# Four more places for split weight tiles in a streaming encoder layer, filled twelve tiles ahead

**Profiler page.** The page is one execution under the profiler, slowest core; times in us unless marked ns, Lnnn a source line. Parts: engine busy times, 40 slices in busy tenths (PEclk is TensorE's granted clock), DMA queues, the critical chain, the costliest instruction groups (busy, mean ns, idle before and its releaser), DMA issues.

```text
span 360.6 us, 8723 instructions; the slowest of 8 cores (357.0 to 360.6 us)
## 1 busy us (share of the span) xinstructions
PE 328.9 (91%) x3743; PEld 297.1 (82%) x3743; DVE 259.0 (72%) x349; ACT 218.6 (61%) x361; POOL 11.4 (3%) x17
## 2 busy tenths in 40 slices
PE   0999999998999999999999997896989999949992
PEld 0898887797877868898898896896979999949992
DVE  1699499878562345988566979719289999998714
ACT  3697435596434438785757867122388888888810
POOL 0000000012011102100000000000000000000000
PEclk9999999999999999999989999898999999969997
DMA  6992739489211246718998362479949999998001
GB/s 144 312 331 93 224 70 70 107 254 304 69 17 43 81 139 233 251 45 263 288 345 332 118 221 73 121 238 274 330 153 282 333 334 332 339 306 296 2 2 62
DMA packets 21870, 70.59 MB, mean 196 GB/s; under 512 B 2656, under 2 KB 5248, under 8 KB 21832
## 3 DMA queue, kind: packets, MB, share of 16 engines
q1 hardware_dynamic: 21832, 70.03, 63.6%
HBM read 68.24 MB, written 1.79 MB: 194 GB/s over the span
## 4 chain that ended last, share of the span: by engine, by line
PE 60%; DVE 27%; ACT 6%; issue 4%; DMA 2%; SPq 0%; ACTq 0%; DVEq 0%
DVE w L1228 15%; PE bank L912 11%; PE bank L953 7%; PE bank L962 6%; PE bank L915 6%; PE bank L838 4%; PE bank L1167 4%; PE bank L1113 4%; PE bank L1049 3%; PE bank L843 2%; DMA w_raw<-in_w_stream 2%; DVE x L1301 2%; PE bank L1069 2%; PE bank L1155 2%; PE bank L1184 2%
## 5 line engine op out<-in xcount | busy, mean ns | idle before, releaser
L1228 DVE SCALAR_TENSOR_TENSOR w<-w_raw,w 128x1024 f16<-128x1024 f32 x104 | 125.0, 1218 | 15.5 <-ACT w L546 15.5
L546 ACT ACTIVATE w<-w_raw 128x1024 f16<-128x1024 f32 x104 | 105.5, 1046 | 2.1 <-PE bank L915 1.6
L912 PE MATMUL bank<-xn,w 128*128 128x132 f16 x1024 | 70.0, 221 | 1.1 <-ACT w L546 1.1
L912 PEld LDWEIGHTS bank<-xn,w 128*128 128x128 f16 x1024 | 61.8, 97 | 4.7 <-issue 4.6
L915 PE MATMUL bank<-xn,w 128*128 128x132 f16 x512 | 40.9, 222 | 0.3
L915 PEld LDWEIGHTS bank<-xn,w 128*128 128x128 f16 x512 | 32.3, 97 | 0.9 <-DVE w L1228 0.8
L912 PE MATMUL bank<-act,w 128*128 128x132 f16 x352 | 25.5, 226 | 4.7 <-DVE act L1542 4.7
L912 PEld LDWEIGHTS bank<-act,w 128*128 128x128 f16 x352 | 22.5, 100 | 5.2 <-DVE act L1542 5.1
L953 PE MATMUL bank<-w,x 128*128 128x256 f16 (+1 forms) x216 | 24.5, 273 | 1.0 <-DVE w L1228 1.0
L891 PE MATMUL bank<-w,x 128*128 128x256 f16 (+1 forms) x216 | 25.4, 273 | 0.0
L1406 DVE TENSOR_TENSOR_SCAN fail<-fail 128x1024 f32<-128x1024 f32 x8 | 18.3, 2288 | 8.3 <-ACT fail L705 8.3
(11 more groups left out here) (204 smaller groups left out, 531.0 us busy)
## 6 DMA issues: line engine op xcount, KB each, us to landing
w_raw<-in_w_stream SPq DMA_DIRECT2D x114, 512.0 KB, 8.6
x_raw<-in_x_list SPq DMA_DIRECT2D x8, 528.0 KB, 10.0
bias<-rel_scratch SPq DMA_DIRECT2D x1, 1024.0 KB, 17.1
out_kb<-k_near SPq DMA_DIRECT2D x1, 576.0 KB, 5.2
own<-in_x_own SPq DMA_DIRECT2D x1, 528.0 KB, 4.8
w_raw<-in_w_stream SPq DMA_DIRECT2D x4, 128.0 KB, 8.6
w_raw<-in_w_stream SPq DMA_DIRECT2D x2, 256.0 KB, 9.8
ckb<-in_cache_kb SPq DMA_DIRECT2D x1, 512.0 KB, 6.0
```

Of the source, the lines that this page charges most:

```text
L546: act.activation(w16[:, w_place(i), 0, :, :], w_raw[raw_place(i)][:, :, :], ACT.Copy, scale=W_LIFT).then_inc(w_hi_done, 1)
L912: pe.matmul(acc_of(s), w16[:, place, 0, s, :], x[:, m, k_of(s), :], start=first_of(s) and m == 0, stop=False)
L1228: dve.scalar_tensor_tensor(w16[:, w_place(i), 1, :, :], w_raw[raw_place(i)][:, :, :], W_LIFT, w16[:, w_place(i), 0, :, :], ALU.mult, ALU.s ...
```

**Old kernel.**

- time, median of 3 runs: 362.47 us (361.39 to 368.26)
- the profiled execution's own time: 362.34 us
- its span, slowest core (core 4): 360.6 us (cores 357.0 to 360.6)
- PE / DVE / ACT busy: 91% / 72% / 61%
- `split_lo`, L1228, x104: 125.0 us busy, 1218 ns each
- `split_hi`, L546, x104: 105.5 us busy, 1046 ns each
- chain that ended last: PE 60%, DVE 27% (L1228 alone 15%), ACT 6%
- mean granted TensorE clock of core 4: 0.971

**Computes.**

```python
D_MODEL, SEQ, DEC_SEQ, D_FF = 1024, 1024, 32, 2816
qa, ka, va, qb, kb, vb, ga, gb = mixer_inputs(rms_norm(x, norm_mix_pre), w_in)
oa = swa(qa, ka, va, sink, table)          # branch A, window of 128 keys
ob = sb_attend(qb, kb, vb)                 # branch B, stick-breaking attention
mix = (sigmoid(ga) * (oa @ w_branch_a) + sigmoid(gb) * (ob @ w_branch_b)) @ w_out
x = x + rms_norm(mix, norm_mix_post)
gate, up = split(rms_norm(x, norm_ffn_pre) @ w_gate_up)
x = x + rms_norm((silu(gate) * up) @ w_down, norm_ffn_post)
```

**Change tried.** Four places of 4 KB per partition are added, in memory that the sample caches, the stored near keys and branch-B queries held; ScalarE waits for the end of the heads (`pv_done`) and of the stores (`near_stored`) ahead of the first split into each. Tiles from split number 40 (`T_GU + 2`) on go round 12 places, and `AHEAD` is 12. `W_PLACES` stays 8, and so do the 17 raw places, the load order, and the numbers of splits among the heads.

```diff
-AHEAD = 8
+AHEAD = 12
...
 def w_place(i):
     i = split_no(i)
+    if i >= 40:
+        return (8, 9, 10, 11, 2, 0, 1, 3, 4, 5, 6, 7)[(i - 40) % 12]
     return i % 8 if i < 16 else (2, 0, 1, 3, 4, 5, 6, 7)[i % 8]
...
+        w_more = [at(f"w_more{n}", [P, 2, 8, P], offset, F16) for n, offset in
+                  enumerate((SUMS_AT + 2 * piece, SUMS_AT + 3 * piece, SUMS_AT + 4 * piece, V_AT + 31104))]
...
+        def w_half(i, half):
+            place = w_place(i)
+            return w16[:, place, half, :, :] if place < W_PLACES else w_more[place - W_PLACES][:, half, :, :]
...
                 prev = place_before(i)
                 if prev is not None:
                     act.wait_ge(*used_at(prev))
+                elif w_place(i) >= W_PLACES:
+                    act.wait_ge(pv_done, N_ITEMS)
+                    act.wait_ge(near_stored, 48)
                 elif w_place(i) >= 6:
                     act.wait_ge(rel_stored, 16)
                 act.wait_ge(w_loaded[raw_place(i)], 16 * raw_count(i))
-                act.activation(w16[:, w_place(i), 0, :, :], w_raw[raw_place(i)][:, :, :], ACT.Copy, scale=W_LIFT).then_inc(w_hi_done, 1)
+                act.activation(w_half(i, 0), w_raw[raw_place(i)][:, :, :], ACT.Copy, scale=W_LIFT).then_inc(w_hi_done, 1)
```

More of the change, by code:

```diff
@@ L903, in own_tile @@
             def own_tile(i, x, k_of, first_of, last_of, acc_of, wait_x=None, done=None, run=8, wait_rest=None):
-                place = w_place(i)
+                hi, lo = w_half(i, 0), w_half(i, 1)
                 pe.wait_ge(w_hi_done, split_no(i) + 1)
@@ L911, in own_tile @@
                         for m in range(1 if wait_rest else 2):
-                            pe.matmul(acc_of(s), w16[:, place, 0, s, :], x[:, m, k_of(s), :], start=first_of(s) and m == 0, stop=False)
+                            pe.matmul(acc_of(s), hi[:, s, :], x[:, m, k_of(s), :], start=first_of(s) and m == 0, stop=False)
                     pe.wait_ge(w_lo_done, split_no(i) + 1)
                     for s in range(at_, at_ + run):
-                        last = pe.matmul(acc_of(s), w16[:, place, 1, s, :], x[:, 0, k_of(s), :], start=False, stop=last_of(s) and not wait_rest)
+                        last = pe.matmul(acc_of(s), lo[:, s, :], x[:, 0, k_of(s), :], start=False, stop=last_of(s) and not wait_rest)
                         if done and s < 7:
@@ L919, in own_tile @@
                         wait_rest(s)
-                        last = pe.matmul(acc_of(s), w16[:, place, 0, s, :], x[:, 1, k_of(s), :], start=False, stop=last_of(s))
+                        last = pe.matmul(acc_of(s), hi[:, s, :], x[:, 1, k_of(s), :], start=False, stop=last_of(s))
                 last.then_inc(used, 1)
@@ L987, in branch_half @@
                     for s in range(4 * half, 4 * half + 4):
-                        pe.matmul(acc(e, half), w16[:, w_place(i), m, s, :], o16[:, 0, s, :], start=(m == 0 and s % 4 == 0), stop=False)
+                        pe.matmul(acc(e, half), w_half(i, m)[:, s, :], o16[:, 0, s, :], start=(m == 0 and s % 4 == 0), stop=False)
                 if j == 0:
@@ L991, in branch_half @@
                 for s in range(4 * half, 4 * half + 4):
-                    last = pe.matmul(acc(e, half), w16[:, w_place(i), 0, s, :], o16[:, 1, s, :], start=False, stop=(s % 4 == 3))
+                    last = pe.matmul(acc(e, half), w_half(i, 0)[:, s, :], o16[:, 1, s, :], start=False, stop=(s % 4 == 3))
                 if half:
@@ L1183, in _ @@
                         for half in range(2):
-                            pe.matmul(acc(E_GU + f, n), w16[:, w_place(T_GU + 2 * f + n), half, k, :], xn[:, 0, k, :],
+                            pe.matmul(acc(E_GU + f, n), w_half(T_GU + 2 * f + n, half)[:, k, :], xn[:, 0, k, :],
                                       start=(k == 0 and half == 0 and n == 0), stop=False, skip_group_check=True)
@@ L1188, in _ @@
                     pe.wait_ge(h_split, k // 2 + 1)
-                    last = pe.matmul(acc(E_GU + f, n), w16[:, w_place(T_GU + 2 * f + n), 0, k, :], xn[:, 1, k, :],
+                    last = pe.matmul(acc(E_GU + f, n), w_half(T_GU + 2 * f + n, 0)[:, k, :], xn[:, 1, k, :],
                                      start=False, stop=(k == KT - 1), skip_group_check=True)
@@ L1227, in split_lo @@
                 dve.wait_ge(w_hi_done, split_no(i) + 1)
-                dve.scalar_tensor_tensor(w16[:, w_place(i), 1, :, :], w_raw[raw_place(i)][:, :, :], W_LIFT, w16[:, w_place(i), 0, :, :],
+                dve.scalar_tensor_tensor(w_half(i, 1), w_raw[raw_place(i)][:, :, :], W_LIFT, w_half(i, 0),
                                          ALU.mult, ALU.subtract).then_inc(w_lo_done, 1)
```

**Effect.** New time over old: 1.0228, so slower.

| | before | after |
|---|---|---|
| median of 4 runs | 365.37 us (361.39 to 385.12) | 384.08 us (370.31 to 398.18) |
| undisturbed runs | 361.39 to 362.47 us | 370.31 us, and 370.05 us in a fifth run |
| ratio | | 1.0228 (95%: 1.016 to 1.0295) |
| profiled execution's own time | 362.34 us | 370.31 us |
| mean span of the 8 cores in it | 358.6 us | 366.7 us |

The medians hold executions in which some cores were granted a lower TensorE clock, with either kernel, so the ratio leaves them out, and further down the spans of single cores with a mean granted clock of at least 0.955, called undisturbed, are compared. Before the change there are 18 such spans, 355.8 to 360.6 us, mean 358.3 us; after it 32, 362.8 to 370.1 us, mean 366.3 us. The change makes the kernel slower by some 8 us. The interval of the ratio holds 1.02, so whether that is more than 2% is not settled.

A forecast was written before the change was run, and what follows sets the result against it. The prediction took VectorE to bound the gate and up stage and TensorE the down stage, with the new stall all on the path: 362.5 + 5.7 (stall) + 1.8 (clock restart) = 370.0 us, range 366.5 to 372.5 us.

The forecast's parts named there:

- The square comes at 238.0 us and TensorE stalls by 5.7 us: Output projection: first square waits behind the last load and split until 238.0 us; TensorE stalls until 238.3 us, +5.7 us.
- The restart of the clock behind the stall costs 1.8 us: Output projection, behind the new stall: TensorE's products run slower after the pause, adding 1.8 us.
- Nothing later gives it back: Stages after the output projection: none of the loss is recovered, as VectorE follows the path through the norm.
- VectorE sets the start of the down stage, so the longer lead gains nothing: Gate and up stage: VectorE is the bound, with 44 splits at either lead, so the stage does not get shorter.
- the down stage keeps its length with four splits less: Down stage: the four splits leaving the program leave here, where TensorE is the bound.
- the range: Whole kernel: the time was to lie within 366.5 to 372.5 us, around 370.0 us.
- slower by over 2%: Whole kernel: outcome given chance 0.56, against 0.42 for within 2% and 0.02 for faster by over 2%.

**Why the forecast mechanism held, and where the prediction missed.**

**The cause.** The change is slower by some 8 us because ScalarE's first square of the output projection now stands in its program behind thirteen splits, the last three of tiles whose loads have to wait for the raw places of the first three w_out tiles. On core 4 of the profiled execution the last of these loads started as w_out tile 2 was done, at 233.6 us, took 3.49 us, its split 1.06 us, and TensorE stood still for 4.97 us (4.92 to 6.21 us over the eight cores, mean 5.55 us) until the square was there. With the three splits moved among the squares and all else of the change kept, the mean span of the cores with a granted clock of at least 0.955 went from 366.3 us back to 358.3 us, that of the kernel before; with the wait for that one load put alone into the kernel before, it rose to 366.6 us.

**The square comes at 238.0 us and TensorE stalls by 5.7 us.** Right: 238.15 us on core 4, and a stall of 5.55 us in the mean of the cores. On core 4 two errors cancelled in the time of the square: the load took 3.49 us and not 4.1, but started 0.8 us later, as the 34 products ahead of it ran longer at the low clock (6.77 us against 5.53). The Trainium skill, "PSUM — Partial Sum Buffer", section "Engine vs sequencer instructions", says that the queues of ScalarE and VectorE are strictly first in, first out; by that rule a ready square can't pass a waiting split, and the trace agrees: the product for the first square was done over 9 us before the square ran.

**The restart of the clock behind the stall costs 1.8 us.** This term was too small. On core 4 the sum and the 16 products behind the stall took 2.1 us more than at the full clock, and the 34 products ahead of it 1.2 us more than in the trace of before. Over the eight cores the stretch from the first w_out product to the first root took 8.07 us more, so 2.5 us besides the stall. The term was read from one row of core 4, 64 products in 5.49 us behind a pause of 2.95 us, and as the price of that pause. Four of the eight cores of the same execution had the same pause and took 3.87 us for the same products, so the pause alone does not set that price.

**Nothing later gives it back.** Right on the mean, not on each core: on core 4 the first 64 gate and up products took 3.87 us after and 5.49 us before, so 1.6 us came back there; over all eight cores it was 0.2 us.

**VectorE sets the start of the down stage, so the longer lead gains nothing.** Right. From the second root to the last pair it is 59.7 us on each of the 24 cores read, with 8, 10 or 12 tiles ahead. Each program has 44 splits in that stage: four tiles ahead of it are four more at its end. With VectorE computing only half of the rest of each of these 44 tiles, the stage fell to 52.1 and 52.6 us on two cores with a full clock in it, and TensorE was busy without a gap. That the down stage keeps its length with four splits less is right too: from the last pair to the last root it is 32.62 us before and 32.69 us after.

**The time, and the step that failed.** The step that failed is the range: sum and range had no term for executions in which some cores are granted a lower clock. The time taken is the median of four runs, 384.08 us, outside of 366.5 to 372.5 us, and three of these four had such cores. In the run of 398.18 us cores 0 to 3, at a mean granted clock of 0.84 to 0.89, took 388.3 to 396.4 us, and cores 4 to 7, at 0.957 to 0.966, took 364.5 to 370.1 us; in that of 374.79 us two cores at 0.916 took 372.3 and 372.9 us. So the term left out is some 6 us for a core at 0.916 and over 20 us at 0.89 and less. The kernel before has such runs too (368.26 us among its first three times, and 385.12 us later, beside its 361.39 us), so they aren't put down to the change; whether the change makes them more frequent isn't settled by these runs, and what lowers the clock in one run and not in the next stays open. Where no core had it, the sum met the time: 370.0 us forecast, 370.31 and 370.05 us measured. Part of that is luck, as the stall was 0.15 us shorter than its term and the clock's cost 0.7 us larger. The prediction held slower by over 2% the likeliest; the ratio of 1.0228 lies there, but its interval of 1.016 to 1.0295 does not settle it.

**What to carry to other kernels.**

A deeper lead needs all its resources deeper: here the split places went from 8 to 12, but the raw places stayed 17, and the added splits reached tiles whose loads depend on the very stage that waits behind them in the engine's program. That cost some 8 us; with the last three splits among the squares the mean core span was back at that of before, and no shorter. Before moving work ahead of a stage, follow each moved piece back through load and buffer to what frees it, and put it behind the work that TensorE wants first. And a buffer in front of an engine whose own work fills its stage shortens nothing.

**What the runs showed of the hardware.**

The low clock of 1.2 GHz does not lie at the same place on every core. In the profiled execution before, the 34 products ahead of the first sum took 5.5 to 5.8 us on four cores and 6.8 to 7.0 us on the other four. Core 4 has one of the short ones, with a granted clock of 0.79 from 229 to 232 us, and core 3 one of the long ones, with 0.50. The cores with the short one then paid 1.6 us more from the first root to the second (17.7 us against 16.1; from 248 to 250 us core 4 was granted 0.50 and core 3 1.00), so that both stretches together, from the first w_out product on, are 40.9 to 41.5 us on every core. With the change the two costs no longer exclude each other: two cores have neither, three have both, and the two stretches together are 48.1 to 50.3 us. A single core's row can thus put a clock cost at a place where the next core doesn't have it, and a cost of clock is better read from the mean of all cores. The Trainium skill, "TensorE: Matmul & The Clock Gate", section "Part 1: The HAM clock gate (the 'warmup' mystery)", says that the point at which the clock changes varies from run to run. Here it varies between the cores of one execution, by the times just given.
